# Expert tiles of 64 rows with fp32 products of two column halves side by side

**Profiler page.** The page is one execution under the profiler, slowest core; times in us unless marked ns, Lnnn a source line. Parts: engine busy times, 40 slices in busy tenths (PEclk is TensorE's granted clock), DMA queues, the critical chain, the costliest instruction groups (busy, mean ns, idle before and its releaser), DMA issues. The chain is left out here.

```text
span 1383.7 us, 21103 instructions
## 1 busy us (share of the span) xinstructions
PE 1210.3 (87%) x7009; PEld 922.0 (67%) x7010; DVE 747.9 (54%) x1250; ACT 579.1 (42%) x849; POOL 142.0 (10%) x129
## 2 busy tenths in 40 slices
PE   5799899999799979779992699999999999999772
PEld 3699877876355667338871478778778877778630
DVE  3356534433456646446646685897531545783157
ACT  2546433111345544222334265776521444662133
POOL 0000000000000000002431200110000000100074
PEclk8799999999899999979996699999999999999986
DMA  9985921259769938975325585999531666583192
GB/s 337 361 291 207 349 97 63 73 188 319 268 218 387 315 112 256 292 214 168 125 104 211 210 325 201 388 388 397 206 116 61 228 243 239 205 303 132 50 384 117
DMA packets 101742, 316.44 MB, mean 229 GB/s; under 512 B 12813, under 2 KB 21501, under 8 KB 95002
## 3 DMA queue, kind: packets, MB, share of 16 engines
q1 hardware_dynamic: 84570, 272.92, 56.5%
q0 software_dynamic: 6432, 23.33, 4.7%
q10 hardware_dynamic: 10672, 19.29, 3.7%
HBM read 281.22 MB, written 101.41 MB: 277 GB/s over the span
## 5 line engine op out<-in xcount | busy, mean ns | idle before, releaser
L2590 DVE TENSOR_TENSOR e_downl<-e_wd,e_downh 128x1024 fp32r<-128x1024 f32 x64 | 74.1, 1221 | 64.9 <-ACT e_downh L2479 64.9
L2656 PE MATMUL e_psY<-e_downh,e_hTh 128*128 128x512 f32 x224 | 93.3, 417 | 14.0 <-DVE e_hTl L2611 12.4
L2656 PE MATMUL e_psG<-e_uph,e_xTh 128*128 128x512 f32 x224 | 91.7, 409 | 0.3 <-issue 0.3
L2479 ACT CAST e_downh<-e_wd 128x1024 fp32r<-128x1024 f32 x64 | 62.4, 1047 | 68.6 <-DMA e_wd<-in_w_exp_down 68.5
L2656 PE MATMUL e_psG<-e_gateh,e_xTh 128*128 128x512 f32 x224 | 89.6, 400 | 0.5 <-DVE e_gatel L2584 0.4
L2657 PE MATMUL e_psG<-e_gateh,e_xTl 128*128 128x512 f32 x224 | 89.4, 399 | 0.0
L2657 PE MATMUL e_psG<-e_uph,e_xTl 128*128 128x512 f32 x224 | 89.3, 399 | 0.0
L2658 PE MATMUL e_psG<-e_gatel,e_xTh 128*128 128x512 f32 x224 | 89.2, 398 | 0.0
L552 PE MATMUL n_psA<-n_wh,u_h 128*128 128x512 f32 (+1 forms) x216 | 88.8, 411 | 0.4 <-DVE n_wl L811 0.4
L2658 PE MATMUL e_psG<-e_upl,e_xTh 128*128 128x512 f32 x224 | 89.1, 398 | 0.0
L2657 PE MATMUL e_psY<-e_downh,e_hTl 128*128 128x512 f32 x224 | 88.5, 395 | 0.0
(11 more groups left out here) (406 smaller groups left out, 2635.2 us busy)
## 6 DMA issues: line engine op xcount, KB each, us to landing
e_wg<-in_w_exp_gate SPq DMA_DIRECT2D x16, 2048.0 KB
e_wu<-in_w_exp_up SPq DMA_DIRECT2D x16, 2048.0 KB
e_wd<-in_w_exp_down SPq DMA_DIRECT2D x16, 2048.0 KB, 14.5
out_k_s<-in_cache_win_k SPq DMA_DIRECT2D x8, 4088.0 KB, 20.8
out_v_s<-in_cache_win_v SPq DMA_DIRECT2D x8, 4088.0 KB, 33.6
a_wring<-in_w_ada SPq DMA_DIRECT2D x16, 1024.0 KB, 5.1
scratch_y<-e_y ACTq DMA_DIRECT2D x56, 256.0 KB, 2.1
n_wr<-in_w_in SPq DMA_DIRECT2D x20, 512.0 KB, 7.0
```

The source lines that it names most:

```text
L2479: nc.scalar.copy(w["down"][H_][:, k, :], ew["down"][:, k, :]).then_inc(s_dh.sem, s_dh.unit)
L2590: nc.vector.tensor_tensor(w["down"][L_][:, k, :], ew["down"][:, k, :], w["down"][H_][:, k, :], ALU.subtract).then_inc(s_dl.sem, s_dl.unit)
L2656: nc.tensor.matmul(dst, left[H_], right[H_], start=first, stop=False)
```

**Starting point.**

| | before |
|---|---|
| time, median of 3 runs | 1382.63 us (1381.8 to 1382.72) |
| profiled execution's own time | 1385.58 us |
| its span | 1383.7 us |
| mean granted TensorE clock | 0.935 |
| TensorE busy | 1210.3 us (87%) |
| TensorE weight loads busy | 922.0 us (67%) |
| VectorE busy | 747.9 us (54%) |
| ScalarE busy | 579.1 us (42%) |
| GpSimd busy | 142.0 us (10%) |
| DMA | 316.44 MB, mean 229 GB/s |
| stores of half a tile's result, 256 KB each | 56 |

**Computes.**

```python
D_MODEL, N_EXPERTS, D_EXPERT = 1024, 16, 512

def decoder_layer(x, c, ...):
    ...                                   # mixing: RG-LRU, dilated attention, output projection
    x = layer_norm(DN_ALPHA * x + gt1 * mixed, ln1_g, ln1_b)
    u2 = x * (1 + sc2) + sh2
    ffn = hier_moe(u2, ...)
    x = layer_norm(DN_ALPHA * x + gt2 * ffn, ln2_g, ln2_b)

def hier_moe(u, ...):
    ...                                   # comb: weight of each row's two experts, 0 elsewhere
    for g in range(N_GROUPS):
        hg = jnp.einsum('btd,edf->btef', u, wg[g])
        hu = jnp.einsum('btd,edf->btef', u, wu[g])
        act = jax.nn.silu(hg) * hu * comb[:, :, g, :, None]
        out = out + jnp.einsum('btef,efd->btd', act, wd[g], preferred_element_type=F32)
```

**Modification.** Tiles have 64 slots. The rows turned are the 64 stationary columns of TensorE, and each block of a product is two fp32 matmuls of 512 columns, one into partitions 0 to 63 and one into 64 to 127 of the same bank. For gate and up a half holds 256 columns of the gate and 256 of the up weights, for down 512 columns of the result. Nothing is split; the weights are copied from the staging buffer to a working buffer, the gate and half of down by ScalarE, the up and the other half of down by VectorE, in pieces of two blocks. Gate and up are loaded in two halves. The hidden rows are turned in the middle of the next tile's gate and up product. The tables of the last stage are loaded after the weights of the experts.

```diff
-SLOT_TILES = 2 * TOK // P + NE
+T = 64
+MORE = TOK // T
+SLOT_TILES = 2 * TOK // T + NE - 1
...
-        w = {n: [sb(f"e_{n}{p}", [P, KD, FE], F32R) for p in "hl"] for n in ("gate", "up")}
+        wgu = sb("e_gu", [P, KD, 2, FE])
+        sb("e_rest", [P, KD, 2, FE])
...
-        w["down"] = [sb(f"e_down{p}", [P, KF, D], F32R) for p in "hl"]
+        wd = sb("e_down", [P, KF, D])
...
             def load_gate_up(e):
...
+                for half in range(2):
+                    done = CH * (e - 1) + CH // 2 * (half + 1)
+                    sp.wait_ge(s_wg.sem, s_wg.at(done))
+                    sp.wait_ge(s_wu.sem, s_wu.at(done))
+                    ks = slice(KD // 2 * half, KD // 2 * (half + 1))
+                    for name in ("gate", "up"):
...
+                        sp.dma_start(ew[name][:, ks, :], src[:, ks, :]).then_inc(s_gu_w[half].sem, s_gu_w[half].unit)
...
+            def bring_gate(e, t):
+                act.sem_inc(s_pass, 1)
+                for c in range(CH):
+                    half = s_gu_w[c // (CH // 2)]
+                    act.wait_ge(half.sem, half.at(2 * (e + 1)))
+                    act.wait_ge(s_gu.sem, s_gu.at(CH * (t - 1) + c + 1))
+                    nc.scalar.copy(wgu[:, 2 * c:2 * c + 2, :, 0:FH],
+                                   ew["gate"][:, 2 * c:2 * c + 2, :].rearrange("p k (h n) -> p k h n", h=2)).then_inc(s_wg.sem, s_wg.unit)
...
+            def bring_up(e, t):
+                for c in range(CH):
+                    half = s_gu_w[c // (CH // 2)]
+                    v.wait_ge(half.sem, half.at(2 * (e + 1)))
+                    v.wait_ge(s_gu.sem, s_gu.at(CH * (t - 1) + c + 1))
+                    nc.vector.tensor_copy(wgu[:, 2 * c:2 * c + 2, :, FH:FE],
+                                          ew["up"][:, 2 * c:2 * c + 2, :].rearrange("p k (h n) -> p k h n", h=2)).then_inc(s_wu.sem, s_wu.unit)
...
-                nc.tensor.matmul(dst, left[H_], right[H_], start=first, stop=False)
-                nc.tensor.matmul(dst, left[L_], right[H_], start=False, stop=False)
-                return nc.tensor.matmul(dst, left[H_], right[L_], start=False, stop=last)
...
+            def side_by_side(dst, left, right, first, last):
+                for half in range(2):
+                    ins = nc.tensor.matmul(dst[half * T:(half + 1) * T, :], left, right(half), start=first, stop=last)
+                return ins
+
+            def gate_up(e, t, par, chunks):
...
+                for c in chunks:
+                    pe.wait_ge(s_wg.sem, s_wg.at(CH * e + c + 1))
+                    pe.wait_ge(s_wu.sem, s_wu.at(CH * e + c + 1))
+                    for k in (2 * c, 2 * c + 1):
+                        last = side_by_side(psG[:, par, :], xT[:, par, k, :], lambda half: wgu[:, k, half, :],
+                                            k == 0, k == KD - 1)
+                    last.then_inc(s_gu.sem, s_gu.unit)
...
                 for k in range(KF):
...
+                    last = side_by_side(psY[:, par, :], hT[:, par, k, :], lambda n: wd[:, k, n * 512:(n + 1) * 512],
+                                        k == 0, k == KF - 1)
                 last.then_inc(s_dn.sem, s_dn.unit)
+
+            def next_gate_up(t, par):
+                e = pe.value_load(route["expert"][0:1, ds(t + 1, 1)], min_val=0, max_val=NE - 1)
+                gate_up(e, t + 1, 1 - par, (0, 1))
+                turn_hidden(t)
+                gate_up(e, t + 1, 1 - par, (2, 3))
 
             def pair(t0):
                 for par in range(2):
                     t = t0 + par
...
+                    turn(t + 2, par, t0 // 2 + 1)
+                    next_gate_up(t, par)
+                    down(t, par)
```

More of the change, by code:

```diff
@@ L194, in program @@
                     "down": sb5("e_wd", [P, KF, D]),
-                    "s_gate": Sem(new_sem("e_wgate"), 16),
-                    "s_up": Sem(new_sem("e_wup"), 16),
+                    "s_gu": [Sem(new_sem(f"e_wgu{h}"), 16) for h in range(2)],
                     "s_d": Sem(new_sem("e_wdn"), 16),
@@ L2173, in routing @@
     count = early("count", [P, NE])
-    cmp = early("cmp", [P, NE, NTT - 1])
+    cmp = early("cmp", [P, NE, MORE])
     ntl = early("ntl", [P, NE])
@@ L2207, in load @@
         sp.dma_start(table[:, :], a["k_route"]).then_inc(s_in.sem, s_in.unit)
-        for name in ("gate", "up"):
-            sp.dma_start(ew[name][:, :, :], a[f"w_exp_{name}"][0, :, :].rearrange("(k p) f -> p k f", p=P)).then_inc(ew[f"s_{name}"].sem, 16)
+        for half in range(2):
+            ks = slice(KD // 2 * half, KD // 2 * (half + 1))
+            for name in ("gate", "up"):
+                src = a[f"w_exp_{name}"][0, :, :].rearrange("(k p) f -> p k f", p=P)
+                sp.dma_start(ew[name][:, ks, :], src[:, ks, :]).then_inc(ew["s_gu"][half].sem, ew["s_gu"][half].unit)
     def tokens(pool):
@@ L2302, in slots @@
         st.link(nc.vector.tensor_tensor(first[:, :], end[:, :], ntl[:, :], ALU.subtract))
-        st.link(nc.vector.tensor_scalar(first[:, :], first[:, :], float(P), None, ALU.mult))
+        st.link(nc.vector.tensor_scalar(first[:, :], first[:, :], float(T), None, ALU.mult))
         st.link(nc.vector.tensor_tensor(slotE[:, :, :], psW.rearrange("p t e -> p e t"), base[:, :, :], ALU.add))
@@ L2357, in experts @@
         s_pass = new_sem("e_pass")
-        s_gu_w, s_d_w = {n: ew[f"s_{n}"] for n in ("gate", "up")}, ew["s_d"]
-        H_, L_ = 0, 1
-        w = {n: [sb(f"e_{n}{p}", [P, KD, FE], F32R) for p in "hl"] for n in ("gate", "up")}
+        s_gu_w, s_d_w = ew["s_gu"], ew["s_d"]
+        FH = FE // 2
+        wgu = sb("e_gu", [P, KD, 2, FE])
+        sb("e_rest", [P, KD, 2, FE])
         at_down = aligned(nc.sbuf_base)
-        w["down"] = [sb(f"e_down{p}", [P, KF, D], F32R) for p in "hl"]
+        wd = sb("e_down", [P, KF, D])
+        early_end = sb("e_early", [P, KF, D])
         ids = sb("e_ids", [P, 2], I32)
         xg = sb("e_x", [P, 2, D])
[L2365 to L2369, removed]
+        xT = sb("e_xT", [P, 2, KD, T])
+        th = sb("e_th", [P, FH])
+        th2 = sb("e_th2", [P, FH])
+        hs = sb("e_h", [P, FH])
+        hT = sb("e_hT", [P, 2, KF, T])
         y = sb("e_y", [P, 2, D // 2])
         zero = sb("e_zero", [P, D // 2])
-        psT = ps("e_psT", [P, 4, P])
-        psG = ps("e_psG", [P, 2, 2, FE])
-        psH = ps("e_psH", [P, KF, P])
+        psT = ps("e_psT", [P, 2, KD, T])
+        psG = ps("e_psG", [P, 2, FE])
+        psH = ps("e_psH", [P, 2, 2 * KF, T])
         psY = ps("e_psY", [P, 2, 512])
+        CH = KD // 2
         s_id = S("e_id")
@@ L2379, in experts @@
         s_tc = S("e_tc", 1, 2)
[L2380 to L2389, removed]
+        s_wg = S("e_wg")
+        s_wu = S("e_wu")
+        s_da = S("e_da")
+        s_db = S("e_db")
+        s_gu = S("e_gu", 1, 2 * CH)
+        s_th = S("e_th")
         s_h1 = S("e_h1", 1, 2)
@@ L2397, in experts @@
         s_un = S("e_un", 16)
-        s_o = [S(f"e_o{p}", 16, 1) for p in range(2)]
+        s_o = [S(f"e_o{p}", 16, 3) for p in range(2)]
         tile_expert = lambda t: t[:, 0:(NT + 1) * NE].rearrange("p (t e) -> p t e", t=NT + 1)
         load_routes, place_tokens, exponentials, sums, slots, s_ready, s_list = routing(
-            nc, a, ident, logits, route, ew, new_sem, sb, at_down, tile_expert(psY[:, 0, :]), tile_expert(psY[:, 1, :]), psH[:, 0, 0:SLOT_TILES])
+            nc, a, ident, logits, route, ew, new_sem, sb, at_down, tile_expert(psY[:, 0, :]), tile_expert(psY[:, 1, :]), psH[0:T, 0, 0, 0:SLOT_TILES])
         block = ctx.enter_context(nc.Block())
         PAIRED = (SLOT_TILES - 1) // 2
-        FULL = (NE - 1) // 2
+        FULL = (2 * TOK // T - 1) // 2
         def each_pair(eng, fn, start=0):
@@ L2425, in load_gate_up @@
             def load_gate_up(e):
-                for name, split in (("gate", GUC // 2), ("up", GUC)):
-                    sp.wait_ge(s_wl.sem, s_wl.at(GUC * (e - 1) + split))
-                    sp.dma_start(ew[name][:, :, :], a[f"w_exp_{name}"][ds(e, 1), :, :].rearrange("o (k p) f -> p (o k) f", p=P)).then_inc(s_gu_w[name].sem, s_gu_w[name].unit)
+                for half in range(2):
+                    done = CH * (e - 1) + CH // 2 * (half + 1)
+                    sp.wait_ge(s_wg.sem, s_wg.at(done))
+                    sp.wait_ge(s_wu.sem, s_wu.at(done))
+                    ks = slice(KD // 2 * half, KD // 2 * (half + 1))
+                    for name in ("gate", "up"):
+                        src = a[f"w_exp_{name}"][ds(e, 1), :, :].rearrange("o (k p) f -> p (o k) f", p=P)
+                        sp.dma_start(ew[name][:, ks, :], src[:, ks, :]).then_inc(s_gu_w[half].sem, s_gu_w[half].unit)
             def load_down(e):
                 if not isinstance(e, int) or e >= 1:
-                    sp.wait_ge(s_dl.sem, s_dl.at(KF * e))
+                    sp.wait_ge(s_da.sem, s_da.at(e))
+                    sp.wait_ge(s_db.sem, s_db.at(e))
```

(181 more changed lines are left out.)

78 lines of the change are left out of this document (18 added, 60 removed).

**Estimate beforehand.** It took TensorE to bound the expert stage, busy 514 of 534 us. From 1382.6, less 38 for products, plus 15 for one-tile experts' loads, less 4 for splitting, came about 1356 us, 8 in 10 between 1315 and 1405.

**Effect.** The kernel now needs 4.1% more time.

The kernel after takes 1439.83 us (1438.89 to 1440.88), beside 1382.68 us (median of 4) for the kernel before on the same chip: a ratio of 1.0409, with a 95% interval from 1.0389 to 1.0429. The change costs 57 us. The forecast was 1356.

What follows compares the result with a forecast made beforehand.

Steps and rivals of the forecast that it cites:

- the gain on the products: Expert stage: 41 tiles of 64 rows take 496 us against 534 before, a gain of 38 us.
- A pair of fp32 products in two column halves: Expert stage: two products in separate column groups overlap, 0.86 us a pair; a 64-row tile takes about 12.1 us.
- 41 tiles: Expert stage: 2,112 rows fill at least 33 tiles of 64, and 16 experts add about half a tile each.
- An expert of one small tile costs 17 us and not 12: First half of expert stage: loading 6.3 MB at 382 GB/s sets the time; 15 us taken off the gain.
- 4 us come back without the splitting of the weights: Ahead of the expert stage's first tile: no splitting of weights there, some 4 us saved.
- The sentence on the other side: Expert stage: tiles cost 13 us for weight loads and mode switches, 43 tiles, 559 us; about 1420 us; slower 0.24.

**Why the prediction was wrong.**

The main cause of the 57 us is that the weights of an expert now come too late. With the weight loads taken away, the kernel before takes 1360.5 us and the kernel after 1360.8, so the difference lies in waiting for loads: they cost the kernel before 16 us and the expert stage of the kernel after 76.6, which is 60 us more and 3 us off the 57.

Forecast and result are 84 us apart. Of these 38 are the gain on the products, which came to nothing, and 46 the weights: the forecast allowed 15 - 4 = 11 us for them and the kernel lost 57.

Point by point:

- *A pair of fp32 products in two column halves costs as much as one (0.86 us), a tile about 12.1 us.* Right. A product leaves two records, and a group of 16 records, eight times two side by side, took 3.48 us from its start to that of the next group: 0.44 us for two side by side, as much as the 0.44 us for one alone (18 records in 7.89 us). So the halves do overlap, and a tile took 11.51 us. The Trainium skill's page "TensorEngine Tiling (Array Packing)", section "Theoretical Speedup", gives up to twice the speed where the small dimension is at most 64; the trace agrees, at 0.44 us for two records side by side and 0.44 for one alone.
- *41 tiles.* There were 44, 3 x 12.1 = 36 us more; the low price of a tile took 44 x 0.6 = 26 us back. The products came to 506 us where 496 were forecast.
- *So 38 us of gain on the products.* This step failed. The 534 us of the stage before, which the 496 were set against, held waits too, 16 us of them for loads; without loads TensorE is busy for 503 us in the stage of either kernel, so the products gained nothing.
- *An expert of one small tile costs 17 us and not 12, since the DMA engines are full; 15 us off in all.* This is the step that failed most. The mechanism was the right one as far as it went, but the term was mis-sized by a factor of 5: 76.6 us. Four one-tile experts took 26.6 to 27.3 us each, 15.1 to 15.7 over the price of a tile, 61 us in all, and two more about 18.
- *4 us come back without the splitting of the weights.* No run takes this term apart.

Why 27 and not 17: the step took the full 382 GB/s of the kernel before for granted. In the kernel after such a round of 27 us is 7 us in which the DMA engines idle and 20 us in which they move the next weights at 339 GB/s. The idle time comes from the order in the queue. The diff turned the order of two loads round: the present expert's down weights now come ahead of the next expert's gate and up weights, in one queue. The down load waits until the last down weights are copied, and the other stands behind it. Down loads asked for by ScalarE, on a queue of their own, brought the ratio to the kernel before from 1.041 to 1.027 (1416.7 us) and the stage down by 23 us. The other order in the one queue brought nothing (1449.3 us): the one-tile experts fell to 18 to 20 us, but then the down weights came late for nearly every expert.

The kernel before with only the order of the loads turned round took 1429.7 us, 52 us more. So such a loss does not need the new tiles; but with the new tiles the old order does not prevent it either.

The rest is bytes. With two queues 54 us of waits were left; half of the bytes through the same waits and copies left 11 (1371.2 us). A tile of 128 rows gave about 18 us of TensorE's work to load the next expert behind (28 tiles in 510 us without loads), and at some 380 GB/s 6.3 MB take about 17 us; a tile of 64 rows gives 11.5. What an expert of one tile gains on TensorE it hands to the DMA engines.

The sentence on the other side gave about 1420 us, which came near by luck: its reason was dearer tiles (13 us), not later weights.

How the 76.6 us split is shown only roughly. About 23 us go with the one queue and 43 with the bytes, which add up only in that order; the 11 that are left may be the price of asking from ScalarE. Two things stay untested: the loading of gate and up in two halves, which the change brought along, and a second staging buffer.

**What to carry to other kernels.**

Where weights stream in behind the work of a tile, the smaller tile must still cover the load of one expert: count the time per expert, not per stage, and take the shortest expert. In one queue with waits in program order, a load that waits for its buffer holds up every load behind it; look at which buffer comes free first, and try two queues for two buffers that come free at different times. Compare both versions with the loads taken away before trusting any gain on the products.

**What the runs showed of the hardware.**

A second issuing queue was worth 23 us of the expert stage: in the stretch of one-tile experts the DMA engines were busy for 0.99 of the time where it was 0.74, and 253 GB/s became 358. The Trainium skill's page "DMA: Bandwidth & Descriptors", section "Issuing engines are not separate DMA queues", says that issuing from several engines saves only the issuing sequencer's time; the trace fits this only if the time that the sequencer waits for a buffer is counted in, 7 us of idle DMA engines a round here. One queue filled the engines nearly as well: with gate and up asked for first they moved 341 GB/s in its stretch of one-tile experts (876 to 968), but then the down weights came late elsewhere.

The granted clock fell during the waits of about 11 us. In the kernel after:

```profile
899.00:903.00 4.00, 0.00 (x0) 0.00 (x0) 0.00 (x0) 0.00 (x0) 0.07 (x1) 0.73 1.05 391
903.00:907.00 4.00, 0.00 (x0) 0.00 (x0) 0.00 (x0) 0.00 (x0) 0.00 (x0) 0.50 1.04 222
907.00:911.00 4.00, 2.40 (x6) 0.77 (x8) 1.29 (x2) 1.99 (x2) 0.00 (x0) 0.50 1.06 389
911.00:915.00 4.00, 4.00 (x12) 0.95 (x8) 1.29 (x2) 2.12 (x3) 0.00 (x0) 0.57 0.27 98
915.00:919.00 4.00, 2.94 (x18) 1.18 (x18) 2.07 (x3) 2.91 (x4) 0.00 (x0) 1.00 0.00 0
```

TensorE had done nothing from 897 on; the clock stood at 0.50, the 1.2 GHz level, when work came at 908.6, and 16 records took 6.55 us where 3.65 is usual, 2.9 us more.

This cost little. In the next round, where the clock rose sooner, the 16 records took 5.01 us, and TensorE then waited longer for the hidden rows, 2.59 us instead of 1.06:

```profile
935.59 5.01 PE L2624 MATMUL e_psG<-e_gu,e_xT 128*64 128x512 f32 x16 [11.32 <-ACT e_gu L2466]
943.19 0.34 PE L2646 MATMUL e_psH<-ident,e_h 64*128 64x64 f32 x4 [2.59 <-DVE e_h L2586]
```

The rounds were 27.25 and 27.01 us long. Of the 1.5 us that the products gained, the round got 0.2; the rest of it was waited for anyway.
